# Two-layer hybrid encoder: the band probabilities' division moved from ScalarE to VectorE, with new stage orders

### Which function is being tuned?

```python
def _sliding_window_attention(q, k, v, sinks, pos_bias):
    ...
    s = jnp.einsum('bcikgd,bcjkd->bckgij', q, kb).astype(jnp.float32) * (HEAD_DIM ** -0.5)
    s = s + pos_bias
    ...
    s = jnp.where(valid, s, NEG_INF)
    sink = sinks.astype(jnp.float32).reshape(1, 1, SWA_KV_HEADS, SWA_GROUP, 1, 1)
    m = jnp.maximum(jnp.max(s, axis=-1, keepdims=True), sink)
    p = jnp.exp(s - m)
    probs = p / (jnp.sum(p, axis=-1, keepdims=True) + jnp.exp(sink - m))
    out = jnp.einsum('bckgij,bcjkd->bcikgd', probs.astype(vb.dtype), vb)
    return out.reshape(B, S, SWA_Q_WIDTH)

def reference(...):
    for layer in range(DEPTH):
        h = _rmsnorm(x, mix_norm_g[layer])
        ...
        x = x + jnp.concatenate([y, y_mem], axis=-1) @ w_out[layer]
        h = _rmsnorm(x, mlp_norm_g[layer])
        x = x + jnp.square(jax.nn.relu(h @ w1[layer])) @ w2[layer]
    return _rmsnorm(x, final_norm_g)
```

### What does the change do?

For each pair of heads the two rows of 128x192 exponentials are multiplied by the reciprocal of their sum by VectorE, in the step `Br` right behind the reciprocal, where ScalarE did it in a step `Bn` of its own after a semaphore. The step `Bn` and the semaphore `band_recip` are gone; VectorE waits for its own reciprocal instead. The lists of all three engines are in a new order, both those of layer 1 and, in smaller moves, those of layer 0. The lists of steps of layer 0 are cut here to one changed line each.

```diff
--- before.py
+++ after.py
@@ -58,9 +58,9 @@
 
 
 STAGES0 = [
-    ('xr', 0, 0), ('xr', 0, 1), ('ns', 0), ('mk', 0, 0), ('mk', 0, 1), ('nsb',), ('msum',), ('xr', 1, 0), ('mk', 1, 0), ('toep',), ('qm', 0, 0), ('xr', 1, 1), ('mv', 0),
-    ('xr', 2, 0), ('xr', 2, 1), ('qm', 0, 1), ('G', 0), ('S', 0, 0), ('S', 0, 1), ('xr', 3, 0), ('S', 0, 2), ('mk', 1, 1), ('S', 0, 3), ('xr', 3, 1), ('G', 1),
-    ('xr', 4, 0), ('xr', 4, 1), ('G', 2), ('mv', 1), ('xr', 5, 0), ('T', 0, 0), ('T', 0, 1), ('xr', 5, 1), ('T', 0, 2), ('T', 0, 3), ('PV', 0, 0), ('PV', 0, 1),
+    ('xr', 0, 0), ('xr', 0, 1), ('ns', 0), ('mk', 0, 0), ('mk', 0, 1), ('nsb',), ('xr', 1, 0), ('msum',), ('mk', 1, 0), ('xr', 1, 1), ('qm', 0, 0), ('toep',), ('mv', 0),
+    ('xr', 2, 0), ('xr', 2, 1), ('qm', 0, 1), ('G', 0), ('S', 0, 0), ('S', 0, 1), ('xr', 3, 0), ('S', 0, 2), ('S', 0, 3), ('mk', 1, 1), ('xr', 3, 1), ('G', 1),
+    ('xr', 4, 0), ('xr', 4, 1), ('G', 2), ('mv', 1), ('xr', 5, 0), ('T', 0, 0), ('T', 0, 1), ('xr', 5, 1), ('T', 0, 2), ('PV', 0, 0), ('T', 0, 3), ('PV', 0, 1),
     ('G', 3), ('PV', 0, 2), ('gate', 0), ('PV', 0, 3), ('G', 4), ('gate', 1), ('gate', 2), ('G', 5), ('gate', 3), ('gate', 4), ('gate', 5),
 ]
 
@@ -70,10 +70,10 @@
 
 
 STAGES1 = [
-    ('K', 0), ('K', 1), ('ns', 2), ('qt', 0, 0), ('qt', 0, 1), ('qt', 0, 2), ('qt', 0, 3), ('V', 0), ('QT', 0), ('V', 1), ('S', 1, 0), ('S', 1, 1), ('B', 0), ('B', 1),
-    ('qt', 1, 0), ('T', 1, 0), ('qt', 1, 1), ('qt', 1, 2), ('qt', 1, 3), ('VT',), ('T', 1, 1), ('QT', 1), ('PV', 1, 0), ('B', 2), ('BT', 0), ('PV', 1, 1), ('BT', 1),
-    ('BV', 0), ('B', 3), ('B', 4), ('BV', 1), ('XT', 0), ('wot', 0, 0), ('B', 5), ('BT', 2), ('wot', 1, 0), ('BT', 3), ('BV', 2), ('XT', 1), ('BV', 3), ('wot', 0, 1),
-    ('BT', 4), ('BT', 5), ('wot', 0, 2), ('wot', 1, 1), ('BV', 4), ('BV', 5), ('wot', 0, 3), ('wot', 1, 2), ('XN', 0), ('wot', 1, 3),
+    ('K', 0), ('K', 1), ('ns', 2), ('qt', 0, 0), ('qt', 0, 1), ('qt', 0, 2), ('qt', 0, 3), ('V', 0), ('QT', 0), ('S', 1, 0), ('S', 1, 1), ('V', 1), ('qt', 1, 0),
+    ('B', 0), ('B', 1), ('qt', 1, 1), ('T', 1, 0), ('qt', 1, 2), ('VT',), ('qt', 1, 3), ('T', 1, 1), ('BT', 0), ('QT', 1), ('PV', 1, 0), ('BT', 1), ('B', 2),
+    ('PV', 1, 1), ('B', 3), ('BV', 0), ('B', 4), ('BV', 1), ('BT', 2), ('B', 5), ('XT', 0), ('wot', 0, 0), ('BT', 3), ('BV', 2), ('BV', 3), ('wot', 1, 0), ('BT', 4),
+    ('XT', 1), ('wot', 0, 1), ('BV', 4), ('BT', 5), ('wot', 0, 2), ('BV', 5), ('wot', 1, 1), ('wot', 0, 3), ('wot', 1, 2), ('wot', 1, 3), ('XN', 0),
 ]
 
 
@@ -109,45 +109,45 @@
 VECTOR_STEPS0 = [
...
-    ('cut', 0), ('qm', 0, 0), ('cut', 1), ('scale', 2, 1), ('split', ('xr', 3)), ('constants',), ('qm', 0, 1), ('taps', 2), ('S', 0, 0), ('S', 0, 1), ('cut', 2),
+    ('cut', 0), ('cut', 1), ('qm', 0, 0), ('split', ('xr', 3)), ('scale', 2, 1), ('constants',), ('qm', 0, 1), ('taps', 2), ('S', 0, 0), ('split', ('G', 1)),
...
 SCALAR_STEPS0 = [
-    ('split', ('xr', 1)), ('squares',), ('ns', 0), ('nsb',), ('split', ('qm', 0, 0)), ('softplus',), ('seed', 0), ('msum',), ('split', ('qm', 0, 1)),
+    ('split', ('xr', 1)), ('squares',), ('ns', 0), ('nsb',), ('seed', 0), ('split', ('qm', 0, 0)), ('msum',), ('split', ('qm', 0, 1)), ('cut', 0), ('softplus',),
...
 QT, WOT = (lambda *hi: split("qt", *hi)), (lambda *hi: split("wot", *hi))
 VECTOR_STEPS1 = [
-    ('split', ('qt', 0, 2)), ('split', ('qt', 0, 3)), ('nv',), ('split', ('V', 0)), ('ns', 2), ('K', 0), ('split', ('V', 1)), ('split', ('qt', 1, 0)), ('V', 0),
-    ('K', 1), ('V', 1), ('S', 1, 0), ('S', 1, 1), ('Sr', 1, 0), ('split', ('qt', 1, 1)), ('B', 0), ('Sr', 1, 1), ('split', ('qt', 1, 2)), ('B', 1), ('Br', 0),
-    ('split', ('qt', 1, 3)), ('Br', 1), ('split', ('wot', 0, 0)), ('PV', 1, 0), ('PV', 1, 1), ('B', 2), ('B', 3), ('BV', 0), ('Br', 2), ('split', ('wot', 1, 0)),
-    ('Br', 3), ('B', 4), ('Br', 4), ('split', ('wot', 0, 1)), ('BV', 1), ('B', 5), ('BV', 2), ('Br', 5), ('split', ('wot', 0, 2)), ('BV', 3), ('split', ('wot', 1, 1)),
-    ('split', ('wot', 0, 3)), ('BV', 4), ('BV', 5), ('split', ('wot', 1, 2)), ('wot', 0, 3), ('split', ('wot', 1, 3)), ('split', ('w1t', 0, 0)), ('wot', 1, 3),
-    ('XN', 0),
+    ('split', ('qt', 0, 2)), ('split', ('qt', 0, 3)), ('split', ('V', 0)), ('nv',), ('ns', 2), ('split', ('V', 1)), ('split', ('qt', 1, 0)), ('K', 0), ('V', 0),
+    ('K', 1), ('S', 1, 0), ('S', 1, 1), ('split', ('qt', 1, 1)), ('Sr', 1, 0), ('V', 1), ('Sr', 1, 1), ('split', ('qt', 1, 2)), ('B', 0), ('split', ('qt', 1, 3)),
+    ('B', 1), ('Br', 0), ('Br', 1), ('split', ('wot', 0, 0)), ('PV', 1, 0), ('B', 2), ('B', 3), ('Br', 2), ('PV', 1, 1), ('BV', 0), ('B', 4), ('Br', 3),
+    ('split', ('wot', 1, 0)), ('split', ('wot', 0, 1)), ('BV', 1), ('B', 5), ('Br', 4), ('Br', 5), ('split', ('wot', 0, 2)), ('BV', 2), ('BV', 3),
+    ('split', ('wot', 1, 1)), ('split', ('wot', 0, 3)), ('BV', 4), ('BV', 5), ('split', ('wot', 1, 2)), ('split', ('wot', 1, 3)), ('wot', 0, 3),
+    ('split', ('w1t', 0, 0)), ('wot', 1, 3), ('XN', 0),
 ]
 SCALAR_STEPS1 = [
-    ('split', ('qt', 0, 2)), ('split', ('qt', 0, 3)), ('split', ('V', 0)), ('ns', 2), ('split', ('V', 1)), ('K', 0), ('split', ('qt', 1, 0)), ('K', 1), ('qt', 0, 3),
-    ('QT', 0), ('V', 0), ('split', ('qt', 1, 1)), ('V', 1), ('S', 1, 0), ('S', 1, 1), ('Sn', 1, 0), ('split', ('qt', 1, 2)), ('B', 0), ('split', ('qt', 1, 3)), ('B', 1),
-    ('Sn', 1, 1), ('Bn', 0), ('split', ('wot', 0, 0)), ('T', 1, 0), ('qt', 1, 3), ('Bn', 1), ('QT', 1), ('T', 1, 1), ('VT',), ('split', ('wot', 1, 0)), ('PV', 1, 0),
-    ('PV', 1, 1), ('BT', 0), ('BT', 1), ('B', 2), ('BV', 0), ('split', ('wot', 0, 1)), ('BV', 1), ('B', 3), ('Bn', 2), ('Bn', 3), ('B', 4), ('BT', 2), ('XT', 0),
-    ('Bn', 4), ('BT', 3), ('BV', 2), ('B', 5), ('BV', 3), ('Bn', 5), ('split', ('wot', 0, 2)), ('split', ('wot', 1, 1)), ('XT', 1), ('BT', 4), ('split', ('wot', 0, 3)),
-    ('BT', 5), ('split', ('wot', 1, 2)), ('split', ('wot', 1, 3)), ('BV', 4), ('BV', 5), ('wot', 0, 3), ('split', ('w1t', 0, 0)), ('XN', 0), ('wot', 1, 3),
+    ('split', ('qt', 0, 2)), ('split', ('qt', 0, 3)), ('split', ('V', 0)), ('ns', 2), ('K', 0), ('split', ('V', 1)), ('split', ('qt', 1, 0)), ('split', ('qt', 1, 1)),
+    ('qt', 0, 3), ('K', 1), ('V', 0), ('QT', 0), ('split', ('qt', 1, 2)), ('S', 1, 0), ('V', 1), ('S', 1, 1), ('Sn', 1, 0), ('split', ('qt', 1, 3)), ('Sn', 1, 1),
+    ('B', 0), ('split', ('wot', 0, 0)), ('T', 1, 0), ('VT',), ('B', 1), ('qt', 1, 3), ('T', 1, 1), ('QT', 1), ('BT', 0), ('PV', 1, 0), ('B', 2), ('PV', 1, 1), ('BV', 0),
+    ('BT', 1), ('B', 3), ('split', ('wot', 1, 0)), ('split', ('wot', 0, 1)), ('B', 4), ('XT', 0), ('BV', 1), ('BT', 2), ('BT', 3), ('split', ('wot', 0, 2)), ('BV', 2),
+    ('B', 5), ('BV', 3), ('BT', 4), ('split', ('wot', 1, 1)), ('split', ('wot', 0, 3)), ('BT', 5), ('BV', 4), ('split', ('wot', 1, 2)), ('BV', 5), ('XT', 1),
+    ('split', ('wot', 1, 3)), ('split', ('w1t', 0, 0)), ('wot', 0, 3), ('XN', 0), ('wot', 1, 3),
 ]
 
 STEPS = [VECTOR_STEPS0 + mlp_stages(0) + VECTOR_STEPS1 + mlp_stages(1), SCALAR_STEPS0 + mlp_stages(0) + SCALAR_STEPS1 + mlp_stages(1)]
@@ -422,7 +422,7 @@
         toep_written, bias_cleared, bias_loaded, bias_masked = (
             sem(n) for n in ("toep_written", "bias_cleared", "bias_loaded", "bias_masked"))
         mem_max, mem_recip, mem_prob = sem("mem_max"), sem("mem_recip"), sem("mem_prob")
-        band_max, band_exp, band_recip, band_prob = (sem(n) for n in ("band_max", "band_exp", "band_recip", "band_prob"))
+        band_max, band_exp, band_prob = (sem(n) for n in ("band_max", "band_exp", "band_prob"))
         tile_updated, tile_squared, tile_added, win_hi, win_split, own_scaled = (
             sem(n) for n in ("tile_updated", "tile_squared", "tile_added", "win_hi", "win_split", "own_scaled"))
         sink_placed, own_split, mix_rstd, y1_hi, h1_hi, h1_split, own_squared = (
@@ -1134,13 +1134,6 @@
                     ins = A.activation(row, row, ACT.Exp, bias=stat[:, s, 1, a:a + 1], accum_out=stat[:, s, 2, a:a + 1])
                 ins.then_inc(band_exp, 1)
 
-            def band_norm(t):
-                act.wait_ge(band_recip, t + 1)
-                for a in range(2):
-                    row = prob[:, t, a, 0:WIN]
-                    ins = A.activation(row, row, ACT.Copy, scale=stat[:, 6 + t, 4, a:a + 1])
-                ins.then_inc(band_prob, 1)
-
             def updated(stage):
 
                 norm, n = norm_after(stage), stage[-1]
@@ -1318,8 +1311,6 @@
                     empties(stage, A.activation(Xt[:, hs], ready(stage)[:, :], ACT.Copy))
                 elif kind == "B":
                     band_exps(stage[1])
-                elif kind == "Bn":
-                    band_norm(stage[1])
                 elif kind == "VT":
                     empties(stage, A.activation(Vn, ready(stage)[:, :].rearrange("p (m v) -> p m v", m=2), ACT.Copy))
                 elif kind == "BT":
@@ -1559,7 +1550,11 @@
             def band_reciprocal(t):
                 s = 6 + t
```

(35 more changed lines are left out.)

### What does the profiler show before the change?

One profiled execution on the slowest core, in us unless ns is written; L12 is line 12 of the kernel. 1 busy time (PEld: TensorE's weight loads), 2 busy tenths in 40 slices (PEclk: granted clock), 3 DMA queues, 4 the chain that ended last, 5 costly groups with the idle time before them and its releaser, 6 DMA issues.

```text
span 529.6 us, 7550 instructions; the slowest of 8 cores (526.3 to 529.6 us)
## 1 busy us (share of the span) xinstructions
PE 483.9 (91%) x2758; PEld 422.9 (80%) x2758; DVE 421.9 (80%) x636; ACT 366.1 (69%) x567; POOL 2.7 (1%) x12
## 2 busy tenths in 40 slices
PE   0899999999999858899999999999978879999994
PEld 0677878788888758799999999999955658888883
DVE  1787288976988998999999867686876589899983
ACT  4774048576888865776666655654789798999782
POOL 0000000000000001000000000000000000000000
PEclk9999999999999897899999999999999999999998
DMA  8932264032664294569777777777993469999941
GB/s 190 331 128 79 92 153 121 4 116 79 199 214 123 85 327 168 178 188 286 232 239 232 228 237 231 223 235 229 274 323 130 156 219 310 330 334 340 317 174 40
DMA packets 39937, 107.17 MB, mean 202 GB/s; under 512 B 3900, under 2 KB 16604, under 8 KB 39900
## 3 DMA queue, kind: packets, MB, share of 16 engines
q1 hardware_dynamic: 37408, 104.79, 62.5%
q10 hardware_dynamic: 2492, 1.90, 2.0%
HBM read 103.99 MB, written 1.11 MB: 198 GB/s over the span
## 4 chain that ended last, share of the span: by engine, by line
PE 78%; DVE 10%; ACT 4%; DMA 4%; issue 2%; SPq 1%; DVEq 0%; ACTq 0%
PE bank L678 21%; PE bank L598 14%; PE bank L600 14%; PE bank L599 13%; PE bank L679 9%; DMA Xp<-xT 3%; DVE ringl L1362 2%; DVE morel L1362 1%; PE bank L661 1%; PE bank L706 1%; ACT wh L1034 1%; PE bank L852 1%; DMA ring<-wst 1%; DVE CS L1362 1%; PE bank L790 1%
## 5 line engine op out<-in xcount | busy, mean ns | idle before, releaser
L1362 DVE TENSOR_TENSOR ringl<-ring,wh 128x1024 fp32r<-128x1024 f32 (+2 forms) x53 | 62.0, 1178 | 14.3 <-ACT wh L1034 13.5
L1034 ACT ACTIVATE wh<-ring 128x1024 fp32r<-128x1024 f32 (+2 forms) x53 | 53.8, 1021 | 27.4 <-DMA ring<-wst 20.4
L598 PE MATMUL bank<-HL,wh 128*128 128x512 f32 (+1 forms) x112 | 44.3, 396 | 15.6 <-DVE ringl L1362 13.5
L1362 DVE TENSOR_TENSOR morel<-more,wh 128x1024 fp32r<-128x1024 f32 (+1 forms) x45 | 53.4, 1208 | 4.1 <-ACT wh L1034 3.2
L678 PE MATMUL bank<-HLw,wh 128*128 128x384 f32 x176 | 52.5, 369 | 2.0 <-DVE CS L1362 2.0
L1034 ACT ACTIVATE wh<-more 128x1024 fp32r<-128x1024 f32 (+1 forms) x45 | 46.3, 1044 | 9.2 <-PE bank L679 6.1
L678 PE MATMUL bank<-hid,wh 128*128 128x384 f32 x176 | 50.5, 359 | 0.0
L599 PE MATMUL bank<-HL,wh 128*128 128x512 f32 (+1 forms) x112 | 42.7, 381 | 0.0
L600 PE MATMUL bank<-HL,ringl 128*128 128x512 f32 (+1 forms) x112 | 42.6, 380 | 0.0
L1042 ACT ACTIVATE half<-bank 128x192 f32<-128x192 f32 x52 | 17.1, 329 | 36.6 <-PE bank L679 36.1
L598 PEld LDWEIGHTS bank<-HL,wh 128*128 128x128 f32 x112 | 21.6, 193 | 21.9 <-issue 13.7
(11 more groups left out here) (344 smaller groups left out, 1401.1 us busy)
## 6 DMA issues: line engine op xcount, KB each, us to landing
ring<-wst SPq DMA_DIRECT2D x79, 512.0 KB, 5.0
more<-wst SPq DMA_DIRECT2D x64, 512.0 KB, 8.4
convslots<-wst SPq DMA_DIRECT2D x41, 512.0 KB, 5.0
Xp<-xT SPq DMA_DIRECT2D x8, 512.0 KB, 14.0
Hw<-HL SPq DMA_DIRECT2D x2, 768.0 KB, 5.5
C<-memT SPq DMA_DIRECT2D x2, 512.0 KB, 14.1
X<-xwin SPq DMA_DIRECT2D x1, 768.0 KB, 5.8
bias<-rep ACTq DMA_DIRECT2D x2, 384.0 KB, 10.8
```

Of the source, the lines that this page charges most:

```text
L598: T.matmul(out, lh, rh, start=first, stop=False)
L1034: A.activation(high(u)[:, cs], slot(u)[:, cs], ACT.Copy).then_inc(unit_hi, 1)
L1362: V.tensor_tensor(low(u)[:, cs], slot(u)[:, cs], as32(high(u)[:, cs]), ALU.subtract).then_inc(unit_split, 1)
```

### How fast was the old version?

| | |
|---|---|
| median of 3 runs | 533.12 us (532.51 to 552.29) |
| the profiled execution | 531.36 us, span of its slowest core 529.6 us |
| spans of the 8 cores | 526.3 to 529.6 us |
| mean granted TensorE clock | 0.983 to 0.990 of full speed |
| busy in the span | TensorE 91%, VectorE 80%, ScalarE 69% |
| layer 1's band attention | 389 to about 420 us of the span |

### What happened to the run time?

New time over old: 0.992, so faster.

The kernel after takes 528.03 us (median of 6 runs, 527.91 to 530.27) where the kernel before takes 532.82 us beside it (median of 6). The ratio is 0.992, with a 95% interval of 0.9903 to 0.9936: 3.4 to 5.2 us faster. The profiled execution has a span of 526.2 us on its slowest core (521.2 to 526.2 us over the cores).

What follows compares the result with a forecast made beforehand. The prediction took ScalarE as full in layer 1's band attention, with at most 5.3 us of TensorE idle time to win. 533.1 us less 2.0 us, with nothing for layer 0, gave about 531.1 us, range 527.5 to 535.0.

Steps and rivals of the forecast that it cites:

- The place: Layer 1's band attention: ScalarE is full and TensorE is not; ScalarE busy 19.83 of 21 us from 389 to 410 us.
- The limit: Layer 1, 389 to 425 us: TensorE busy 30.69 of 36 us, so at most 5.3 us of idle time can be won.
- VectorE's price: Layer 1's band attention: twelve scalings of 128x192 cost VectorE at most 4.2 us, from a row of 348 ns.
- The gain: Layer 1's band attention: about 40% of TensorE's 5.3 us idle time back, some 2 us, as ScalarE's splits and copies come sooner.
- The handover: Layer 1's band attention: one handover between ScalarE and VectorE is gone for each pair of heads; no separate size given.
- The way to the other side: VectorE's scalings delay low parts, or a reordered bank or slot adds a wait: about 536 us; no separate chance given.
- Layer 0: Layer 0's new order moves little, since TensorE's 13.0 us wait precedes all reordering: given nothing, a few tenths either way.
- Carried to the end: Output projection and MLP behind layer 1's attention: some 2 us won there reaches the end, the MLP shifting as a whole.

### Why was the prediction right in direction and what it missed?

The kernel went from 532.8 to 528.0 us, a ratio of 0.992 (0.9903 to 0.9936), where 2.0 us of gain and 531.1 us were forecast, in a range of 527.5 to 535.0 us. **The main cause is that the move and the new order of layer 1 work together.** In the stretch from the first query matmul to the first MLP matmul of layer 1, on cores whose clock held, the kernel before takes 53.0 us, the new order alone 51.4 us (on its one such core), the move alone 53.7 to 53.8 us, and both 48.3 us. The gain of 4.7 us is 1.6 us for the order, and 3.1 us for the move made in that order. The spans of whole cores point the same way: over the cores whose mean granted clock was above 0.96, layer 1's whole change gives 4.9 us, the new order alone 1.8 us, and the move alone costs 0.8 us.

**The place: right. The limit: only in part.** The prediction said that ScalarE was full in layer 1's band attention while TensorE had idle time, and that the gain would come out of that idle time. It did: before, TensorE was busy 45.4 of 53.0 us; after, 45.2 of 48.3 us. Its work did not change, its idle time fell from 7.6 to 3.1 us. But ScalarE's load did not by itself set the old kernel's time: with 3.9 us less of it and nothing put on VectorE the old order won only 1.3 us.

**VectorE's price: right as a bound.** At most 4.2 us were given to twelve scalings on VectorE, from a row of 348 ns. They take 319 ns each, and 3.3 us together:

```profile
L1556 DVE TENSOR_SCALAR prob<-prob,stat 128x192 f32<-128x192 f32 x12 | 3.3, 319 | 0.2
```

The Trainium skill (VectorE: DVE Perf Modes, "The perf-mode tier table") lists a float32 multiply by a scalar between SBUF tiles at twice the base rate. With the fixed 150 cycles or so and the 0.96 GHz of the same page of the Trainium skill ("Side-by-side: where the cycles go for N=2048 bf16") an estimate for 192 columns is (96 + 150) / 0.96 = 256 ns; the trace's 319 ns is longer than that. For ScalarE the Trainium skill (ScalarE: Activation LUTs, "What ACT_TABLE_LOAD costs") gives about 280 ns + 0.833 ns per column with one per-partition operand. That makes an estimate of 440 ns for 192 columns, and the trace of before agrees with 446 ns.

**The gain: mis-sized, and half of its reason wrong.** The forecast gave 2.0 us, and the medians differ by 4.8 us. The step that failed is "I expect about 40% of the 5.3 us of idle time back, some 2 us, as ScalarE's splits and copies out of PSUM come sooner". Two things were wrong with it.

First, its size. The idle time was counted from 389 us on; the stretch that the lists rearrange begins with the query projection, where the idle time is 7.6 us in all. Of this 4.5 us came back where the clock held.

Second, its reason. Relief of ScalarE by itself is worth little in the old order: with the scaling left out altogether and the old lists kept, the stretch took 51.7 us, a gain of 1.3 us. And VectorE's part was not free there: with VectorE scaling in the old lists it took 53.7 us, 2.1 us more than with nobody scaling. In the new order the same two comparisons come out the other way: 51.4 us with ScalarE scaling, 48.3 us with nobody, and 48.3 us with VectorE. So the new order makes the relief worth 3.1 us instead of 1.3, and VectorE's price nothing instead of 2.1. I gave the new order of layer 1 no term of its own; its interaction with the move decided. That the measured time still lies in the forecast range is in part luck: without the fall of the clock told below the slowest core would have been up to 1.6 us faster, about 526.4 us as an estimate from the two stretches, and outside it.

The traces show where. Of TensorE's waits before, 4.9 us were for low parts of the attention outputs (2.4), for the memory probabilities (1.7) and for the queries that ScalarE copies out of PSUM (0.8); with the new lists alone, on the core without a fall of the clock, none of these is left. In their place, with the new order and ScalarE scaling, TensorE's transposes wait for the scaled probabilities:

```profile
PE bank L768 <- ACT prob L1141: 2.0, 4, 0.9
```

With VectorE scaling in the same order this row is gone, and so is one of 0.5 us for the scores' step of VectorE; they are 2.5 of the 3.1 us. It was not the place of ScalarE's steps alone: with two of them sooner this wait fell from 1.7 to 0.8 us on a core with the same fall of the clock, a new one of 0.5 us for other work of ScalarE came up, and the stretch stayed at 53.1 to 53.3 us. Which of the single moves in the lists carries the gain was not tested.

**The handover: nothing in the old order, and not separated in the new.** The prediction counted a handover saved for each pair of heads. The exponentials' sum goes to VectorE for the reciprocal in either kernel; the way back to ScalarE is what falls away. In the old lists TensorE had no wait for the scaled probabilities, so there was none to win. In the new order the wait of 2.0 us went away, and no run tells how much of it was the handover and how much ScalarE's other work.

**The way to the other side: it exists, but smaller.** The prediction named VectorE's scalings standing ahead of low parts in its list, at about 536 us. With the move alone this happened: VectorE waited 1.06 us for an exponential, scaled, split weights, and made a low part for which TensorE had waited 1.8 us. Its size was 0.7 us against before, not the 2.9 us that 536 us puts on it, and the new order removed it. (The sum behind the 536 us doesn't come out either: 533.1 + 4.2 us on the path would be 537.3 us.)

**Layer 0: right.** Its new order was given nothing. With the old lists of layer 0 and the new layer 1 the kernel took 527.5 and 528.3 us, as with both (528.0 us).

**Carried to the end: right.** The MLP of layer 1 shifted as a whole. Its first product took 52.8 us instead of 53.1 us; every kernel with the new lists has 52.8 us and every one with the old has 53.1 us, so these 0.3 us belong to the order. Its second product and the end took 48.8 us instead of 49.4 us. All of this lies behind the issue of the output's transfer, which took 3.1 to 3.3 us to the end of the span instead of 3.6 to 4.1 us. Every other kernel that was run has 3.1 to 3.5 us there, also those with only one half of the change, so it is unlikely to be the change's; why it differs is open.

**What took part of the gain back.** A fall of the clock that was not forecast. In 5 of 8 cores the granted clock fell to half for 3.4 us in the new stretch, and those took 49.8 to 49.9 us instead of 48.3 us. The slowest core was one of them, so in the profiled execution 3.1 of 4.7 us reached the kernel's time from this stretch.

### What carries over to other kernels?

Moving work from a full engine to a freer one and rearranging the ordered lists belong to one change: the same move lost 0.7 us in the old order and won 3.1 us in the new. Where two halves of a change may need each other, run each alone, and run both orders with the work left out: where leaving it out gains nothing more than moving it, as here (48.3 us in both), the new owner carries it for free. Count the idle time of the limiting engine over the whole stretch that the new lists rearrange, not only over the lines that the diff moves.

### What did the runs show of the hardware?

The granted clock of TensorE fell from 2.4 to 1.2 GHz inside a stretch in which TensorE had hardly paused. Windows of the kernel after on core 0, around the fall at 403.3 us (the column ahead of the DMA share is the clock):

```profile
390.00:400.00 10.00, 10.00 (x74) 7.44 (x73) 7.93 (x21) 8.06 (x21) 0.00 (x0) 1.00 0.97 312
400.00:403.00 3.00, 2.24 (x18) 1.25 (x15) 2.85 (x11) 3.00 (x12) 0.00 (x0) 1.00 0.59 236
403.00:407.00 4.00, 4.00 (x17) 3.02 (x16) 3.73 (x9) 3.32 (x9) 0.00 (x0) 0.57 0.02 6
407.00:417.00 10.00, 9.96 (x70) 6.81 (x68) 6.11 (x14) 7.17 (x16) 0.00 (x0) 1.00 0.49 147
```

TensorE was full up to 400 us and busy 2.24 of the next 3 us, and then ran at half speed for 3.4 us. On cores 2, 6 and 7 the same program had no fall there, on the kernel before no core had one, though TensorE paused more in it; with the new order and ScalarE scaling seven of eight cores had one, of 3.4 or 6.8 us, and with the move alone five of eight. What a fall costs depends on the kernel. One of 3.4 us made the stretch 0.8 to 0.9 us longer with either half of the change alone (51.4 to 52.2, 53.7 to 54.6 us) and 1.5 to 1.6 us longer in the kernel after, where TensorE had the least idle time; one of 6.8 us made it 1.9 us longer with the new order and ScalarE scaling, 2.4 us with the move alone, and 3.1 us with the new order and nobody scaling. Why some orders and some cores have it stays open; on the slowest core of the profiled execution it took 1.6 of the 4.7 us.
